# Second layer with unsplit fp32 weights and two 64-column products side by side

**Trace summary.** How to read it: one execution, slowest core, us unless ns; L and a number is a source line. 1 busy time by engine, 2 the same in 40 slices (tenths; PEclk the granted TensorE clock), 3 DMA queues, 4 the chain that set the end, 5 groups by cost and what they waited for, 6 DMA issues and landing times.

```text
span 481.8 us, 6880 instructions; the slowest of 8 cores (477.4 to 481.8 us)
## 1 busy us (share of the span) xinstructions
PE 464.7 (96%) x2274; PEld 367.9 (76%) x2274; DVE 368.9 (77%) x370; ACT 319.6 (66%) x416; POOL 22.9 (5%) x36
## 2 busy tenths in 40 slices
PE   6899999999999999999999999999999999999994
PEld 6388888888899899988788888876458557877772
DVE  2479875755585687877899998766787977999983
ACT  3636358632434447838987777756997878998952
POOL 0004500000000000000000000000240000000001
PEclk9899999999999999999999999999999999999998
DMA  7999169520079852489999999999999999999911
GB/s 211 320 325 326 56 187 313 199 88 0 1 234 307 333 176 87 176 263 324 347 326 333 345 335 343 338 341 337 339 333 336 333 345 335 333 338 344 353 51 22
DMA packets 17827, 125.68 MB, mean 261 GB/s; under 512 B 1976, under 2 KB 2112, under 8 KB 2944
## 3 DMA queue, kind: packets, MB, share of 16 engines
q1 hardware_dynamic: 17792, 125.24, 78.0%
HBM read 124.97 MB, written 0.26 MB: 260 GB/s over the span
## 4 chain that ended last, share of the span: by engine, by line
PE 78%; issue 7%; ACT 7%; DVE 4%; DMA 3%; SPq 0%; DVEq 0%; ACTq 0%
PE ps L1340 17%; PE ps L1342 16%; PE ps L1341 16%; PE ps L1674 6%; ACT wH L547 4%; DMA raw<-weights 3%; PE ps L1346 3%; PE ps L1513 3%; PE ps L1347 2%; PE ps L1769 2%; PE ps L1360 1%; PE ps L1411 1%; PE ps L1469 1%; PE ps L1415 1%; PE ps L1421 1%
## 5 line engine op out<-in xcount | busy, mean ns | idle before, releaser
L907 DVE TENSOR_TENSOR wL<-raw,wH 128x2048 fp32r<-128x2048 f32 x68 | 154.9, 2291 | 16.2 <-ACT wH L547 10.6
L547 ACT ACTIVATE wH<-raw 128x2048 fp32r<-128x2048 f32 x68 | 129.7, 1917 | 19.7 <-PE ps L1342 12.0
L907 DVE TENSOR_TENSOR lo_more<-raw_more,wH 128x2048 fp32r<-128x2048 f32 x34 | 77.7, 2291 | 7.0 <-ACT wH L547 6.9
L547 ACT ACTIVATE wH<-raw_more 128x2048 fp32r<-128x2048 f32 x34 | 64.8, 1914 | 3.7 <-PE ps L1342 2.4
L1340 PE MATMUL ps<-wH,hfH 128*128 128x512 f32 x88 | 35.4, 402 | 0.3 <-DVE lo_more L907 0.3
L1346 PE MATMUL ps<-wH,hf 128*128 128x512 f32 x84 | 34.4, 409 | 1.0 <-DVE hf L939 0.3
L1341 PE MATMUL ps<-wH,hfL 128*128 128x512 f32 x88 | 34.4, 391 | 0.0
L1340 PE MATMUL ps<-wH,hnH 128*128 128x512 f32 x72 | 28.9, 401 | 0.1
L1341 PE MATMUL ps<-wH,hnL 128*128 128x512 f32 x72 | 28.0, 389 | 0.0
L1340 PE MATMUL ps<-hnH,wH 128*128 128x512 f32 x64 | 25.6, 400 | 0.0
L1342 PE MATMUL ps<-hnL,wH 128*128 128x512 f32 x64 | 25.0, 391 | 0.0
(11 more groups left out here) (307 smaller groups left out, 1023.5 us busy)
## 6 DMA issues: line engine op xcount, KB each, us to landing
raw<-weights SPq DMA_DIRECT2D x78, 1024.0 KB, 16.6
raw_more<-weights SPq DMA_DIRECT2D x36, 1024.0 KB, 16.9
bias_rows<-rows SPq DMA_DIRECT2D x2, 1024.0 KB, 15.0
xrow<-xw SPq DMA_DIRECT2D x3, 512.0 KB, 14.7
mrow<-mem SPq DMA_DIRECT2D x1, 1024.0 KB, 25.9
x<-xw SPq DMA_DIRECT2D x1, 512.0 KB, 4.8
out<-res SPq DMA_DIRECT2D x1, 256.0 KB, 3.0
cst_sb<-cst SPq DMA_DIRECT2D x1, 182.5 KB, 5.9
```

Source lines behind the costliest of these rows:

```text
L547: A(wH[:, i % HI, :], raw_slots[SLOT[n]], ACT.Copy).then_inc(hi_ready, 1)
L907: V.tensor_tensor(lo_slots[SLOT[n]], raw_slots[SLOT[n]], wH[:, i % HI, :].bitcast(F32), ALU.subtract).then_inc(lo_ready, 1)
```

**Old kernel.**

| what | value |
|---|---|
| time, median of 3 runs | 504.16 us (501.85 to 510.98) |
| profiled execution, span of the slowest core (core 1) | 481.8 us |
| profiled execution, spans of the 8 cores | 477.4 to 481.8 us |
| TensorE (PE) matmul busy | 464.7 us, 96% |
| VectorE (DVE) busy | 368.9 us, 77% |
| ScalarE (ACT) busy | 319.6 us, 66% |
| chain that ended last | PE 78%, issue 7%, ACT 7%, DVE 4%, DMA 3% |

**Reference program.**

```python
# layer 1 (mixer 1); proj = hn @ b_w_in + b_b_in
m_out = conv_mixer(proj[..., :-X_WIDTH], ...)          # GLU, 31 taps, LayerNorm, swish
xq = proj[..., -X_WIDTH:]
x_out = cross_attn(xq, kv[..., :X_WIDTH], kv[..., X_WIDTH:])
x = x + jnp.concatenate([m_out, x_out], axis=-1) @ w_out[layer]     # (1024 + 512) x 1024
hn = rmsnorm(x, norm_ffn_g[layer])
gu = hn @ ffn_w_gu[layer]                                           # 1024 x 5632
x = x + (jax.nn.silu(gu[..., :FFN_HIDDEN]) * gu[..., FFN_HIDDEN:]) @ ffn_w_down[layer]   # 2816 x 1024
return rmsnorm(x, final_norm_g)
```

**Patch.** From the query projection xq1 on (and for out1, gu1 and down1) the weights are no longer split: ScalarE and VectorE make no parts of them, and TensorE reads the chunk as it landed, in fp32. The stationary side is the 64 own tokens alone, in fp32. Of every two neighbouring products one writes partitions 0 to 63 of its PSUM bank and the other partitions 64 to 127 (`side`), for different parts of the contraction; the product with `fold` adds the two halves, as it did before. The splitting of the activations (mix1, hf1, hid1 to act1) goes too. xq1's rows are folded and turned in the same way, and its row factor is copied to both halves of the partitions by a small product. vals1b keeps its split.

```diff
-WHOLE = [FIRST["conv"]] + list(range(FIRST["conv"] + 3, FIRST["xq1"] + 2)) + [FIRST["out1"], FIRST["out1"] + 1, FIRST["gu1"] + 1, FIRST["down1"] + 3]
+WHOLE = [FIRST["conv"]] + list(range(FIRST["conv"] + 3, FIRST["xq1"] + 2)) + list(range(FIRST["out1"], NCH))
...
                 if n == FIRST["down1"]:
-                    sp.wait_ge(ln_lo, 2)
+                    sp.wait_ge(chunk_done, FIRST["out1"] + 6)
...
@block.scalar
-            hi(FIRST["out1"] + 2)
             softmax_exp(1, OWN)
...
-            for half in range(2):
-                ks = slice(4 * half, 4 * half + 4)
-                act.wait_ge(ln_silu, half + 1)
-                A(mix1[:, ks, 0:OWN], yn[:, ks, :], ACT.Copy).then_inc(ln_hi, 1)
...
-            norm_hi(FFN1)
-            ahead(FIRST["gu1"])
             square(FFN1)
...
             for j in range(1, NB + 1):
-                after = FIRST["gu1"] + 2 * j
-                if j > 1:
-                    gate_up(j - 1)
-                ahead(after)
...
+                if j < NB:
+                    gate_up(j)
                 hidden_silu(j - 1)
...
@block.vector
-            norm_lo(FFN1)
             renew(6, True)
...
+                V.tensor_tensor(act1[:, 2 * j:2 * j + 2, :], ps[:, 4 + j % 2, P:2 * P].rearrange("p (k t) -> p k t", t=OWN),
+                                silu1[:, j % 2, :].rearrange("p (k t) -> p k t", t=OWN), ALU.mult).then_inc(h_done[1], 1)
...
@block.tensor
+            def side(bank, i):
+
+                return ps[i * OWN:(i + 1) * OWN, bank, :]
...
+            def half_rows(n, c, bank, a):
+
+                pe.wait_ge(landed[SLOT[n]], 16 * HELD[n])
+                for kk in range(4):
+                    ins = mm(side(bank, kk % 2), a(4 * c + kk), whole(n, kk), start=(c == 0 and kk < 2), stop=(c == 1 and kk >= 2))
+                ins.then_inc(chunk_done, 1)
...
+            half_rows(FIRST["xq1"], 0, 6, own_rows1)
             unit_turn(3)
-            whole_rows(FIRST["xq1"] + 1, 1, 6)
+            half_rows(FIRST["xq1"] + 1, 1, 6, own_rows1)
...
+            def half_pairs(n, k, a, first, last):
+
+                pe.wait_ge(landed[SLOT[n]], 16 * HELD[n])
+                for b in range(2):
+                    for kk in range(2):
+                        ins = mm(side(6 + b, kk), a(k + kk), whole(n, 2 * kk + b), start=first, stop=last)
                 ins.then_inc(chunk_done, 1)
...
             pe.wait_ge(xo_hi, 2)
-            attended(0)
-            attended(1)
-
+            for c in range(2):
+                half_pairs(FIRST["out1"] + c, 2 * c, lambda k: xo1[:, k, :], c == 0, False)
             for c in range(2, 6):
                 if c in (2, 4):
-                    pe.wait_ge(ln_lo, c // 2)
-                mixed(c)
+                    pe.wait_ge(ln_silu, c // 2)
+                half_pairs(FIRST["out1"] + c, 2 * OUT_ORDER[c], lambda k: yn[:, k, :], False, c == 5)
...
-            pe.wait_ge(n_lo, split_before(FFN1, 1) + 1)
+            ffn_rows = lambda k: xg[:, k // 4, (k % 4) * OWN:(k % 4 + 1) * OWN]
             for j in range(NB):
...
                 for c in range(2):
-                    n = FIRST["gu1"] + 2 * j + c
-                    if n in PLACE:
-                        half_width(n, c, j % 4, lambda k: hf1[:, k, :])
-                    else:
-                        half_unsplit(n, c, j % 4, lambda k: hf1[:, k, :].bitcast(F32))
+                    if j == 0:
+                        pe.wait_ge(n_gain, 2 * FFN1 + c + 1)
+                    half_rows(FIRST["gu1"] + 2 * j + c, c, j % 4, ffn_rows)
                     if j and c == (j == 1):
                         hidden_fold(j - 1)
...
             for c in range(NB - 1):
-                pe.wait_ge(act_lo[1], c + 1)
-                if FIRST["down1"] + c in PLACE:
-                    pairs(FIRST["down1"] + c, c, 6, both, lambda k: act1[:, k, :], c == 0, False)
-                else:
-                    pair_unsplit(FIRST["down1"] + c, c, 6, lambda k: act1[:, k, :].bitcast(F32))
+                pe.wait_ge(h_done[1], c + 1)
+                half_pairs(FIRST["down1"] + c, 2 * c, lambda k: act1[:, k, :], c == 0, False)
```

More of the change, by code:

```diff
@@ L263, in build @@
         halves = place("halves", [P, 2, BLK], at=at_f)
[L264 to L267, removed]
+        xo1 = place("xo1", [P, XH, OWN], at=at_mix + 4 * KB)
+        act1 = place("act1", [P, 2 * NB, OWN], at=at_hn)
         silu1 = place("silu1", [P, 2, P], at=at_hn + 26 * KB)
-        hid1 = place("hid1", [P, 2, P], at=at_hn + 27 * KB)
         res = place("res", [P, D], at=at_hn + 12 * KB)
@@ L292, in build @@
         kv_k, kv_v = sem("kv_k"), sem("kv_v")
-        xo_blank, s_rcp = sem("xo_blank"), sem("s_rcp")
+        s_rcp = sem("s_rcp")
         s_acc, s_max, s_exp, s_norm, pt_tr, pt_copy, xo_acc, xo_hi, xo_lo = (sem(n) for n in (
@@ L298, in build @@
         x_new = sem("x_new")
-        h_silu, h_done, act_tr, act_hi, act_lo = [[sem(f"{n}{layer}") for layer in range(2)] for n in (
-            "h_silu", "h_done", "act_tr", "act_hi", "act_lo")]
+        h_silu, h_done = [[sem(f"{n}{layer}") for layer in range(2)] for n in ("h_silu", "h_done")]
+        act_tr, act_hi, act_lo = sem("act_tr"), sem("act_hi"), sem("act_lo")
         c_glu, c_sig, c_u, c_tr, c_ub, c_prod_pool, c_prod_dve, c_prod_act, c_sum, c_done = (sem("c_" + n) for n in (
             "glu", "sig", "u", "tr", "ub", "prod_pool", "prod_dve", "prod_act", "sum", "done"))
-        ln_sum, ln_cent, ln_sq, ln_part, ln_scaled, ln_var, ln_ms, ln_root, ln_norm, ln_silu, ln_hi, ln_lo = (sem("ln_" + n) for n in (
-            "sum", "cent", "sq", "part", "scaled", "var", "ms", "root", "norm", "silu", "hi", "lo"))
+        ln_sum, ln_cent, ln_sq, ln_part, ln_scaled, ln_var, ln_ms, ln_root, ln_norm, ln_silu = (sem("ln_" + n) for n in (
+            "sum", "cent", "sq", "part", "scaled", "var", "ms", "root", "norm", "silu"))
         r_out, r_out_dve, r_fold, r_gu, r_gu_fold, r_root, r_root_copy = (sem(n) for n in (
             "r_out", "r_out_dve", "r_fold", "r_gu", "r_gu_fold", "r_root", "r_root_copy"))
+        q_root, q_root_copy = sem("q_root"), sem("q_root_copy")
         dw_turned = sem("dw_turned")
@@ L322, in build @@
         SS, MS, RT, MAXI, NEG, ESUM, ERCP, OSS, OMS, ORT, LB, TOP = 0, 10, 20, 30, 34, 38, 42, 46, 54, 62, 70, 94
-        LBV, OML, ZERO, RT2, PSS, ONE, SPARE, INV_D = 102, 110, 118, 119, 120, 124, 125, 159
+        LBV, OML, ZERO, RT2, PSS, ONE, SPARE, RT1, INV_D = 102, 110, 118, 119, 120, 124, 125, 158, 159
         SCORES = (4, 6)
@@ L367, in normed @@
                 return memH[:, ks, m], memL[:, ks, m]
-            if u == FFN0:
-                return hfH[:, ks, :], hfL[:, ks, :]
-            return hf1[:, ks, 0:OWN], hf1[:, ks, OWN:P]
+            return hfH[:, ks, :], hfL[:, ks, :]
         def turned(g):
@@ L528, in _ @@
             turn_weights()
-            pool.wait_ge(chunk_done, FIRST["vals1a"] + 1)
-            nc.gpsimd.memset(xo1[:, :, OWN:P], 0.0).then_inc(xo_blank, 1)
             products(5, rows_pool[:, :, :])
@@ L716, in hidden_hi @@
             def hidden_hi(j):
-                act.wait_ge(act_tr[0], j + 1)
+                act.wait_ge(act_tr, j + 1)
                 A(actH[:, 2 * j:2 * j + 2, :], ps[:, 4 + j % 2, 0:256].rearrange("p (k t) -> p k t", t=P),
-                  ACT.Copy).then_inc(act_hi[0], 1)
+                  ACT.Copy).then_inc(act_hi, 1)
             norm_hi(FFN0)
@@ L790, in _ @@
             conv_taps(4, rows_dve, 12, 26)
+            act.wait_ge(q_root, 1)
+            A(sm(RT1), ps[:, 7, 0:1], ACT.Copy).then_inc(q_root_copy, 1)
+            act.wait_ge(q_root_copy, 1)
             act.wait_ge(chunk_done, FIRST["xq1"] + 2)
-            A(halves[:, 0, :], ps[:, 6, :], ACT.Copy, scale=sm(RT, MIX1)).then_inc(xq_row, 1)
+            A(halves[:, 0, :], ps[:, 6, :], ACT.Copy, scale=sm(RT1)).then_inc(xq_row, 1)
             conv_taps(4, rows_dve, 26, TAPS)
@@ L795, in _ @@
             for h in range(XH):
-                A(xqT1[:, h, :], ps[:, 7, h * P + OWN:(h + 1) * P], ACT.Identity, bias=c1("xq1", h)).then_inc(xq_done, 1)
+                A(xqT1[:, h, :], ps[:, 7, h * OWN:(h + 1) * OWN], ACT.Identity, bias=c1("xq1", h)).then_inc(xq_done, 1)
             table_for(ACT.Exp)
-            hi(FIRST["out1"] + 2)
             softmax_exp(1, OWN)
@@ L809, in _ @@
             table_for(ACT.Sqrt)
-            act.wait_ge(xo_blank, 1)
             act.wait_ge(xo_acc, 2)
-            A(xo1[:, :, 0:OWN], ps[:, 1, 0:XH * OWN].rearrange("p (h t) -> p h t", t=OWN), ACT.Copy).then_inc(xo_hi, 1)
+            A(xo1[:, :, :], ps[:, 1, 0:XH * OWN].rearrange("p (h t) -> p h t", t=OWN), ACT.Copy).then_inc(xo_hi, 1)
             act.wait_ge(ln_ms, 1)
@@ L828, in evacuate @@
                 A(halves[:, 0, :], ps[:, 6, :], ACT.Copy).then_inc(r_out, 1)
[L830 to L833, removed]
             evacuate()
             table_for(ACT.Sqrt)
-            norm_hi(FFN1)
-            ahead(FIRST["gu1"])
             square(FFN1)
```

(81 more changed lines are left out.)

**Estimate beforehand.** The end was taken to be bound by DMA: last landing 459.5 us, plus 2 for the last chunk, 1 for its copy and 8.6, a span of about 471, down 11; so 504.2 - 11 = 493 us, range 486 to 503.

**Effect.** The kernel now needs 1.4% more time.

The changed kernel takes 509.03 us (median of 4 runs, 507.8 to 512.11) against 503.0 for the kernel before (median of 4, 501.71 to 510.98). The medians stand at 1.012; with like runs compared the ratio is 1.0139, 95% interval 1.0112 to 1.0165. It is slower, by some 6 to 7 us.

A forecast was written before the change was run, and what follows sets the result against it.

The forecast's parts named there:

- 39 chunks at 1.72 us: From 372.16 us on, 39 chunks take 67 us if both sides of the array work at the same time.
- The folding, priced at 0.84 us: Behind the convolution, eleven foldings of 0.84 us add 9 us to TensorE's sum, which ends at 455 us.
- incomplete overlap: An overlap of only 1.6, 2.15 us a chunk, would end within 1% of before; chance of within 2% 0.26.
- The overlap, its main doubt: Full or nearly full overlap likeliest, 1.72 us a chunk; with none, 3.43 us and span 532; slower by over 2% 0.17.
- The bound by DMA: At the end, TensorE's 455 us comes ahead of the last weight landing, 459.5 us, giving a span of about 471 us.
- The size of the gain: The span falls by 11 us, from 481.8 to about 471 us; faster by over 2% 0.57.
- The waits for splits: Before, each chunk waits for a split on ScalarE and VectorE ahead of it; the change takes those splits away.
- the query projection at half the products: Saves 3.4 us of TensorE earlier, but cannot move the last landing of the weights.

**Why the prediction was wrong.**

The forecast was 493 us, 11 us faster. The measured time is 509 us, 6 us slower than the 503.0 of before.

**The main cause.** On every core of the profiled execution of the changed kernel, two 64-column fp32 products running at once on real data bring TensorE's granted clock from 1.00 to 0.81 some 5 to 11 us after out1 begins, and it stays there to the end of the products, but for dips to 0.50 of some 3 us. On core 0, whose first layer ran at full clock before, after and with zeros, the spans were 478.0 us before, 484.5 after, and 468.0 with the same instructions multiplying zeros at clock 1.00. So the change itself gives 10.0 us, and the lower clock takes 16.5: 6.5 us slower, and the measured times differ by 6.0. Runs of the changed kernel on real data say the same: in two of the four, a pair of cores kept a mean clock of 0.99 and ended at 467.0 to 470.7 us, where the forecast had a span of 471. Which cores keep their clock, and why, stays open. The slowest core, which sets the time, had a mean clock of 0.89 to 0.90 in every run.

**The step that failed.** The prediction priced 39 chunks at 1.72 us, by the spacing of a product at clock 1.00, and let that clock stand for the whole stage. It had only the instructions in view and not what two at once do to the clock. The chunk took 1.76 us in out1 before the fall and 2.18 after it. Two chunks of gu1 and their folding took 4.94 us before the change, 4.62 with it on zeros, and 5.58 on data. The folding, priced at 0.84 us, is a smaller miss in the same sum: it took 1.04 at clock 1.00 and 1.22 at 0.81. The prediction's own sum said that 2.15 us a chunk would give the gain away; it named incomplete overlap as the way to get there, and the clock got there instead.

**The overlap, its main doubt, was right.** With all products on one side a chunk took 3.47 us and the core ended at 533.5; the prediction had 3.43 and 532 for this case. Side by side at clock 1.00 it took 1.76 us. The Trainium skill (TensorEngine Tiling (Array Packing), section Tiling Modes) says that different tiles can execute weight loads and products in parallel. The trace agrees: 1.76 us side by side against 3.47 on one side.

**The bound by DMA was right in mechanism, and out of reach at 0.81.** With zeros, TensorE caught up with the weights on core 0, stood idle for 0.9 us before each of the last two fetches, the last of which landed at 457.4 us, and the cores ended at 468.0 to 472.7, where the prediction had 471. With data, the last folding products began at 475.72 us, some 20 us after the last landing.

**The size of the gain was a little too large.** It was read from the slowest core of the profile, 481.8 us, which began out1 2.5 us after core 0, ran its first products in a dip of its clock (0.91 from 360 to 380 us) and was 3.8 us longer. Without the lower clock, on zeros, the time fell by 7.9 us, not 11. The waits for splits, which the prediction named without a price, were small: of the 4.94 us that two chunks of gu1 and a folding took before, products and folding make 4.58 (twice 1.87, and 0.84).

**Work that was taken away gave nothing back.** The splits gone from ScalarE and VectorE (64 and 81 us of busy time) and the query projection at half the products did not bring out1 forward: on core 0 it began at 369.64 us before and at 371.24 after. TensorE there waited 2.1 us for ScalarE to hand over the query rows and ran slower for a while after it (granted clock 0.89 from 345 to 360 us); with zeros, where it kept 1.00, out1 began at 369.92.

The rule for such a fall stands in the Trainium skill (TensorE: Matmul & The Clock Gate, Part 1): a peak-current limit takes the array to 13/16 of its clock, and all-zero operands do not trip it. The runs agree on both: 0.81 with data, 1.00 with zeros. The Trainium skill says there that it takes a whole die. Here the measurement differs: in the profiled execution of the changed kernel cores 2 to 5, two of either die, were at 0.81 from about 69 to 232 us, in the first layer, while cores 0, 1, 6 and 7 were at 1.00.

**What to carry to other kernels.**

A product is priced by its spacing at the clock that it will have, not the clock of the products that it replaces: a change that makes the array do more at once can lose the clock that its sum takes for granted. Before such a change is rolled out, run it with zeros beside it; the difference is what the clock takes. And it may pay to put the denser products only where the stage is short: changing the last 11 chunks alone gave 0.991 of before, all 39 chunks and the query projection 1.0139. That it was the short stage that did it is not shown: in the profiled execution the cores that set the time kept 1.00 through those chunks.

**What the runs showed of the hardware that was not expected.**

- The granted clock has a steady value between its two levels of 1.2 and 2.4 GHz: 0.81, which is 1.94 GHz, held for 90 to 100 us behind the convolution (with dips of some 3 us to 0.50, the lower level) and for 155 to 185 us in the first layer.
- Dense products alone need not bring it: with all products on one side, 64-column fp32 products one at a time from 371 to 524 us, with a single pause of 0.8 us, kept 1.00 on core 0. In the profiled execution of the kernel before, the split products also kept 1.00 on core 0, from the first slice up to 470 us.
- Neighbouring cores go together. With only down1 changed, cores 2, 3, 6 and 7 were at 0.81 in the first layer and at 1.00 in down1, cores 0, 1, 4 and 5 the other way round; a core that ran the first layer at 0.81 ended some 18 us later (core 2 at 492.8 us, core 0 at 474.4).
